# Layer 0's mixer projections as three rounded passes, query and key norms on token lanes, a band mask added by a product

## The chip, the cores and the metric

The kernel runs on one core of a Trainium2 chip as one program. The metric is the device time of one execution in microseconds. Shown is the median of three runs.

## The reference

Two blocks of two layers each, on 256 tokens of width 1024, in float32. The first block (mLSTM with neighbourhood attention, differential attention, memory cross attention, SwiGLU) hands its 256 tokens to the second, where the change lies. A layer of the second block works on 256 tokens `x` and 256 context tokens `xc`, both in layer 0 and only partly on the context in layer 1:

```python
h = rms_norm_2(x, n1) * (1 + sc1) + sh1
hc = rms_norm_2(xc, n1) * (1 + csc1) + csh1
a_b, a_c, a_h, b_v, b_g, c_q, c_k, c_v, d_q, d_k, d_v = split_proj(h @ w_in)
...
ya = short_conv_mixer(a_b, a_c, a_h, conv_a)
yb = conformer_conv(b_v, b_g, conv_b, conv_b_bias, cln_g, cln_b)
yc = window_attention(apply_rope(q_heads(c_q), cos, sin), apply_rope(kv_heads(c_k), cos, sin),
                      kv_heads(c_v), kc_c, vc_c, sink)
yd = global_attention(apply_rope(rms_norm_2(q_heads(d_q), qn_g), cos, sin),
                      apply_rope(rms_norm_2(kv_heads(d_k), kn_g), cos, sin), kv_heads(d_v), kc_d, vc_d)
x_new = x + g1 * (jnp.concatenate([ya, yb, yc, yd], axis=-1) @ w_out)
h2 = rms_norm_2(x_new, n2) * (1 + sc2) + sh2
x_new = x_new + g2 * expert_choice_ffn(h2, router, w_gate, w_up, w_down)
```

The short convolution has 3 taps, the conformer's 31, with a layer norm and silu behind; the window reaches 128 tokens to each side and takes the whole context; there are 16 experts of 32 tokens each. There are four heads of 64 for c and for d and two key heads each, so `d_q` has 256 columns and `d_k` and `d_v` 128 each. The same mixers run on the context in layer 0.

## The kernel before, in words

Each engine runs its own list of instructions, written by one function per engine, and waits on semaphores (`after`, `full`, `freed`). Weights stream through a ring of 12 slots in SBUF in the order of `weight_plan`. A projection's output lies in one of eight PSUM banks; a bank is opened again when the engine that evacuates it has freed it.

A product of the first block runs as three rounded passes (`passes`): weight and input are each split into a rounded high part and a rest, and TensorE adds high x high, low x high and high x low. ScalarE rounds a weight unit into one of four high slots (`split_through`), GpSimd subtracts to get the low part in place (`low_parts` in the changed kernel, a loop over `split_units` before). `split_units` ends before the second block: there `first2` is the first unit of `in2`, and seven raw slots and four high ones become ring slots for plain fp32 weights.

The input projection of a layer of the second block is cut into five blocks of columns, `IN2_BLOCKS`, of two weight units each, which TensorE takes in this order: b (the long convolution's `bv0`, `bv1`, `bg0`, `bg1`), d (queries `dq0`, `dq1`, key `dk0`, values `dv`), c (the same for the window), ab (`ab0`, `ab1`, `ac0`, `ac1`) and ah (`ah0`, `ah1`). In layer 0 each has 512 tokens, 256 of `x` and 256 of the context. `chunk` makes 128 output columns on partitions, eight products over the width of 1024. `queries` makes the same out of two groups of 64 columns, since its heads are not neighbours in the weight. `values2` makes values with tokens on partitions. Layer 0's b block runs in two halves: the context's tokens first (`chunk_half`, ahead of `x` being normed), then those of `x`.

The work around it in layer 0, by engine:

- ScalarE evacuates each bank, squares the queries and keys, and takes the square roots of their norms (`roots`).
- VectorE makes the 31 taps of the convolution over two channel halves of 512 columns (its first tap in line 2776, the others in line 2778), each reading two rows in SBUF, and behind them the norms and the rotary turns of queries and keys. `square_sums2` on TensorE adds the squares over the 64 lanes of a head by a product with a block matrix, which leaves each head's sum on all its 64 lanes and 512 tokens wide; VectorE takes a reciprocal of that width.
- The attention has eight units in layer 0. A unit's `scores` go to a bank, `maxima` on VectorE scales them, for the window's first units adds the band mask `bias`, and takes the row maxima; `turn` transposes the exponentials, and `turned values` follow. Between the first units TensorE makes the last chunks, `ah0` and `ah1` (`behind_unit`).
- GpSimd makes some small products for the expert router's gates (line 1692) and the short convolution (lines 1700 to 1704).
- SyncE issues the loads. The loads of a slot wait for its last reader. Behind the mixer, the weights of the out projection and then of the experts are loaded into the slots that come free.

## Time and profile before

| | |
|---|---|
| median of three runs | 2424.68 us (2417.89 to 2424.94) |
| the profiled execution | 2422.05 us, of it 2420.2 us span |
| TensorE busy | 2194.9 us, 91% |
| VectorE busy | 752.2 us, 31% |
| ScalarE busy | 634.4 us, 26% |
| GpSimd busy | 739.4 us, 31% |
| mean granted clock of TensorE | 0.959 |

The profile is one execution, seen from each engine: busy time is the time in which an instruction runs, the granted clock is TensorE's share of its full speed. An average over 2.4 ms says little on a stage of 150 us, so the stage is read by itself: which engine it waits for, instruction by instruction.

### The profile page before, as it was taken

Reading aid. Unit: us, or ns where it says so; the run is one execution under the profiler, and the core shown is the slowest. Engines: PE = TensorE matmul, PEld = TensorE weight load, DVE = VectorE, ACT = ScalarE, POOL = GpSimd, SP = SyncE. Lnnn points to the kernel's source line nnn. Section 1 sums busy time; section 2 is a strip of 40 time slices with the busy share of each in tenths; the row PEclk is TensorE's granted clock in tenths of the full one; section 3 lists DMA queues with packets and bytes.
Section 4 is the critical chain, followed back from the end, with each engine's and each line's share of the span. In section 5 each row is a group of like instructions: output and inputs, shape, how many; then the busy total and the mean of one; then the engine's idle time right before and its main releaser. Section 6 shows DMA issues by size and latency. Waiting matters only on the chain.

```text
span 2420.2 us, 32871 instructions
## 1 busy us (share of the span) xinstructions
PE 2194.9 (91%) x13382; PEld 1354.8 (56%) x13382; DVE 752.2 (31%) x1440; ACT 634.4 (26%) x925; POOL 739.4 (31%) x624
## 2 busy tenths in 40 slices
PE   7998999999799999999999999999889996888886
PEld 7876789878687898865543333333257642222221
DVE  4864220122622212377523222222147420010101
ACT  3544333434544334212512000010022420000001
POOL 7665367897283777710300000000000200000000
PEclk9999999999899999999999999999999998999997
DMA  9433759755157697441215899999962369999997
GB/s 299 140 118 126 261 199 317 244 179 178 36 182 254 208 324 241 143 177 39 86 53 209 341 427 429 429 429 428 424 232 78 134 277 423 427 428 429 429 428 307
DMA packets 151381, 635.98 MB, mean 263 GB/s; under 512 B 7816, under 2 KB 14216, under 8 KB 120920
## 3 DMA queue, kind: packets, MB, share of 16 engines
q1 hardware_dynamic: 148224, 623.78, 66.4%
q0 software_dynamic: 2608, 9.25, 1.3%
q8 instruction: 86, 1.41, 0.2%
q10 hardware_dynamic: 424, 1.22, 0.2%
q14 instruction: 39, 0.32, 0.0%
HBM read 633.17 MB, written 1.05 MB: 262 GB/s over the span
## 4 chain that ended last, share of the span: by engine, by line
PE 65%; DMA 20%; DVE 7%; ACT 3%; POOL 3%; issue 2%; SPq 1%; DVEq 0%; ACTq 0%; POOLq 0%
PE bank L1375 14%; PE bank L624 9%; PE bank L626 9%; PE bank L625 9%; DMA ring<-in_w_gate 9%; DMA ring<-in_w_up 8%; PE bank L1188 4%; PE bank L1333 3%; DMA ring<-in_w_down 3%; PE bank L847 2%; PE bank L1197 2%; PE bank L970 2%; POOL ring_r L1639 2%; PE bank L824 1%; PE bank L1205 1%
## 5 line engine op out<-in xcount | busy, mean ns | idle before, releaser
L1375 PE MATMUL bank<-ring,arena 128*32 128x512 f32 x4424 | 657.4, 630 | 120.6 <-DMA ring<-in_w_gate 53.9
L1639 POOL TENSOR_TENSOR ring_r<-ring,ring_r 128x512 fp32r<-128x512 f32 (+1 forms) x468 | 575.2, 1274 | 294.4 <-ACT ring_r L1734 265.6
L1375 PEld LDWEIGHTS bank<-ring,arena 128*32 128x32 f32 x4424 | 192.7, 115 | 560.3 <-issue 536.6
L624 PE MATMUL bank<-ring_r 128*128 128x256 f32 (+1 forms) x1504 | 463.4, 308 | 14.2 <-POOL ring_r L1639 8.6
L626 PE MATMUL bank<-xT_r,ring_r 128*128 128x256 f32 x1248 | 354.9, 284 | 0.0
L625 PE MATMUL bank<-ring_r 128*128 128x256 f32 x1104 | 312.9, 283 | 0.0
L624 PEld LDWEIGHTS bank<-ring_r 128*128 128x128 f32 x1504 | 289.8, 193 | 37.4 <-issue 18.0
L1734 ACT ACTIVATE ring_r<-ring 128x2048 fp32r<-128x2048 f32 (+1 forms) x119 | 216.7, 1827 | 289.2 <-DMA ring<-in_ffn_w_gu 141.2
L626 PEld LDWEIGHTS bank<-xT_r,ring_r 128*128 128x128 f32 x1248 | 240.1, 192 | 0.0
L625 PEld LDWEIGHTS bank<-ring_r 128*128 128x128 f32 x1104 | 211.6, 192 | 0.7 <-issue 0.5
L1668 POOL TENSOR_TENSOR arena<-const 128x1024 f32<-128x1024 f32 x6 | 12.0, 2003 | 594.8 <-DVEq L2288 525.5
L1766 ACT ACTIVATE arena<-bank 128x512 f32<-128x512 f32 (+1 forms) x144 | 83.7, 581 | 260.6 <-PE bank L836 71.9
L2256 ACT ACTIVATE arena<-bank 128x512 f32<-128x512 f32 x24 | 13.0, 594 | 489.2 <-PE bank L1375 489.2
L2969 DVE TENSOR_TENSOR x<-x,bank 128x512 f32<-128x512 f32 x80 | 52.2, 683 | 212.5 <-PE bank L1452 212.2
L1188 PE MATMUL bank<-xT,ring 128*128 128x512 f32 (+1 forms) x320 | 112.4, 509 | 3.9 <-ACTq L2204 1.9
L1639 POOL TENSOR_TENSOR spare_r<-spare,ring_r 128x512 fp32r<-128x512 f32 x76 | 100.6, 1364 | 11.9 <-ACT ring_r L1734 7.2
L1188 PEld LDWEIGHTS bank<-xT,ring 128*128 128x128 f32 x320 | 64.1, 203 | 47.8 <-issue 38.6
L2944 DVE TENSOR_TENSOR arena<-bank,arena 128x512 f32<-128x512 f32 x24 | 15.4, 685 | 234.1 <-PE bank L1375 234.1
L626 PE MATMUL bank<-ring_r 128*128 128x512 f32 x208 | 84.5, 406 | 0.0
L624 PE MATMUL bank<-ring_r,arena_r 128*128 128x512 f32 (+1 forms) x208 | 79.2, 381 | 2.2 <-POOL ring_r L1639 1.8
L1700 POOL TENSOR_TENSOR arena<-arena 128x512 f32<-128x512 f32 (+1 forms) x4 | 3.8, 952 | 246.4 <-ACTq L1772 246.2
L625 PE MATMUL bank<-ring_r,arena_r 128*128 128x512 f32 (+1 forms) x208 | 78.5, 378 | 0.0
(356 smaller groups left out, 2720.3 us busy)
## 6 DMA issues: line engine op xcount, KB each, us to landing
ring<-in_w_gate SPq DMA_DIRECT2D x52, 2048.0 KB, 17.2
ring<-in_w_up SPq DMA_DIRECT2D x52, 2048.0 KB, 17.3
ring<-in_w_down SPq DMA_DIRECT2D x40, 2048.0 KB, 18.1
ring<-in_ada_w SPq DMA_DIRECT2D x41, 1024.0 KB, 7.5
ring<-in_w_down SPq DMA_DIRECT2D x41, 1024.0 KB, 18.2
ring<-in_ffn_w_gu SPq DMA_DIRECT2D x35, 1024.0 KB, 5.6
ring<-in_w_up SPq DMA_DIRECT2D x18, 1024.0 KB, 8.7
ring<-in_w_gate SPq DMA_DIRECT2D x17, 1024.0 KB, 5.0
```

What stands on the lines that cost most here:

```text
L624: pe.matmul(dst, w_hi, v_hi, start=first, stop=False)
L625: pe.matmul(dst, w_lo, v_hi, start=False, stop=False)
L626: return pe.matmul(dst, w_hi, v_lo, start=False, stop=last)
L847: mm = pe.matmul(b[p0:p0 + dv, 256 * i:256 * i + 256], u["v"][kb][:, i * dv:(i + 1) * dv], probsT_of(u)[:, kb, :], start=(kb == 0), stop=( ...
L970: mm = pe.matmul(b[32 * j:32 * j + 32, :], scT[:, UK * h + k, :], ws[j][:, k], start=(h == 0 and k == 0), stop=(h == 1 and k == UK - 1))
L1188: mm = pe.matmul(b[:, 0:n], wb(c)[:, at:at + P], xT[:, c, 0:n], start=(c == 0), stop=(c == KC - 1))
L1333: mm = pe.matmul(b[:, :], src[:, t * P:t * P + P], wb(c), start=(c == 0), stop=(c == KC - 1))
L1375: mm = pe.matmul(dst[nb][CAP * b:CAP * b + CAP, :], src[:, c, CAP * b:CAP * b + CAP], rooms[b % G], start=bi_first, stop=bi_last)
L1639: pool.tensor_tensor(lo[:, c], whole[:, c], hi_of(u)[:, c, 0:n], ALU.subtract).then_inc(*signal("w_lo", (u, c)))
L1734: act.activation(hi_of(u)[:, 0:kc, 0:n_col], room_of(slot)[:, 0:kc, 0:n_col], ACT.Copy).then_inc(*signal("w_hi", u))
L1766: link(act.activation(dst, src, func))
L2969: dve.tensor_tensor(xs, xs, bank[bank_at][:, :], ALU.add).then_inc(m["sum_free"], 1)
```

## The change

- The units of layer 0's five blocks join `split_units`: ScalarE rounds them, GpSimd makes their low parts, and TensorE makes the chunks in three rounded passes (`split_chunk`, `split_block`). GpSimd makes the low parts of block b at the end of its list for the first block, and those of d, c, ab and ah in one piece behind the router's small products (`lows`).
- The normed input is split too. ScalarE writes the high part of the tokens of `x` (`h_hi`) straight from the bank; VectorE scales the bank in place and subtracts. For the context VectorE does both.
- In the b block the two halves stay, but the half of `x` goes over the width outermost, so that its four banks are finished together.
- The query columns of the weight are put in another order when the inputs are laid out (heads of a pair swapped), so that a query chunk is a plain chunk of 128 columns. `queries` is gone, in layer 1 too.
- In layer 0 the values are made as a chunk with tokens along the columns and turned by four transposes (`turn_values`).
- Norms, in both layers: the sums of squares have the tokens on partitions, two columns a tile of 128 tokens, so that square root and reciprocal work on 8 columns; `spread_norms` brings the result back to 64 lanes a head by products with the identity into a bank, which VectorE reads.
- The band mask is added by a product of identity and mask into the bank of the scores; VectorE's two operations for it are gone.
- The loads of the out projection wait for the last read of `ah`, since the ring's slots stay with the rounded weights until then.

```diff
-    first2 = [key[0] for key, _ in units].index("in2")
+    first2 = [key[0] for key, _ in units].index("out2")
...
+        h_hi, h_lo = ring_r[:, MEM_HI:X_HI + 1].rearrange("p s a b -> p (s a b)").rearrange("p (c n) -> p c n", c=KC), xT_r
...
+                                masked = u["mask"] is not None and kb == 0
                                 mm = pe.matmul(b[:, at:at + 256], u["q"][c][:, t * P:t * P + P], u["k"][kb][c],
-                                               start=(c == 0), stop=(c == nk - 1))
+                                               start=(c == 0), stop=(c == nk - 1 and not masked))
+                            if masked:
+                                mm = pe.matmul(b[:, at:at + 256], ident, u["mask"][:, t, :], start=False, stop=True)
...
+                def split_block(key):
+                    parts = [split_weights(key, h) for h in range(2)]
+                    def chunk_of(c, at, wait):
+                        u, hi, lo = parts[c // UK]
+                        if wait:
+                            chunk_split(u, c % UK)
+                        return hi[:, c % UK, at:at + P], lo[:, c % UK, at:at + P]
+                    return chunk_of
+                def split_chunk(name, wb, at, wait=False):
+                    key = ("c", layer, name)
+                    b = open_bank(key, LATE_BANK[name]) if name in LATE_BANK else dense_bank(key)
                     for c in range(KC):
-                        if not first and name == "bv0" and c % 2 == 0:
-                            pe.wait_ge(*after("hT_odd" if c // 2 % 2 else "hT", (layer, 0, c // 2)))
-                        mm = pe.matmul(b[:, SEQ * s:SEQ * s + SEQ], wb(c)[:, at:at + P], xT[:, c, SEQ * s:SEQ * s + SEQ],
-                                       start=(first and c == 0), stop=(not first and c == KC - 1))
-                    return mm
+                        mm = passes(b[:, :], wb(c, at, wait), (h_hi[:, c], h_lo[:, c]), c == 0, c == KC - 1)
+                    mm.then_inc(*filled_now(key))
...
+                    for i, (name, at, b) in enumerate(early):
+                        for c in range(KC):
+                            passes(b[:, SEQ:2 * SEQ], wb0(c, at - IN2_BLOCKS[0][1], i == 0), (h_hi[:, c, SEQ:2 * SEQ], h_lo[:, c, SEQ:2 * SEQ]),
+                                   c == 0, False)
                     turn_hidden(0)
-                    for name, at, b in early:
-                        chunk_half(name, b, wb0, at - IN2_BLOCKS[0][1], 0, False)\
-                            .then_inc(bank_full[fills[("c", layer, name)][0]], 1)
-                        last_fill[0] = full(("c", layer, name))
+                    for c in range(KC):
+                        if c % 2 == 0:
+                            pe.wait_ge(*after("hT_odd", (layer, 0, c // 2)))
+                        for name, at, b in early:
+                            mm = passes(b[:, 0:SEQ], wb0(c, at - IN2_BLOCKS[0][1], False), (h_hi[:, c, 0:SEQ], h_lo[:, c, 0:SEQ]), False, c == KC - 1)
+                            if c == KC - 1:
+                                mm.then_inc(bank_full[fills[("c", layer, name)][0]], 1)
+                                last_fill[0] = full(("c", layer, name))
+                    read(("in2", layer, "b"), 2)
...
+                def turn_values(name):
+                    pe.wait_ge(*after("proj", ("vT", name)))
+                    b = dense_bank(("vt", name))
+                    for t in range(4):
+                        mm = pe.transpose(b[:, P * t:P * t + P], qk[:, VT_AT[name], P * t:P * t + P], ident)
+                    mm.then_inc(*filled_now(("vt", name)))
...
-                        pe.matmul(b[:, 0:n], con("blk64"), sq[:, i, 0:n], start=True, stop=True).then_inc(*filled_now(("qss", layer, name)))
+                        for t in range(n // P):
+                            mm = pe.matmul(b[:, 2 * t:2 * t + 2], sq[:, i, P * t:P * t + P], con("blk64")[:, ::HD], start=True, stop=True)
+                        mm.then_inc(*filled_now(("qss", layer, name)))
+                def spread_norms(names):
+                    for name in names:
+                        n = n_tok if name[1] == "q" else 2 * SEQ
+                        pe.wait_ge(*after("ssq", ("root", layer, name)))
+                        b = open_bank(("rn", layer, name), SPREAD_BANK[name])
+                        for t in range(n // P):
+                            for h in range(2):
+                                one_head = qvar[:, NORM_AT[name], 2 * t + h:2 * t + h + 1].to_broadcast([P, HD])
+                                mm = pe.matmul(b[HD * h:HD * h + HD, P * t:P * t + P], one_head, ident, start=True, stop=True)
+                        mm.then_inc(*filled_now(("rn", layer, name)))
...
+                                split_chunk(f"{blk}q{i}", wb, P * i, wait=i == 0)
                         if blk == "c":
                             square_sums2(("dq0", "dq1"))
-                        chunk(blk + "k0", wb, 2 * P, 2 * SEQ)
-                        values2(blk + "v", wb, 3 * P)
+                        if layer:
+                            chunk(blk + "k0", wb, 2 * P, 2 * SEQ)
+                            values2(blk + "v", wb, 3 * P)
+                        else:
+                            split_chunk(blk + "k0", wb, 2 * P)
+                            split_chunk(blk + "v", wb, 3 * P)
+                        read(("in2", layer, blk), 2)
                         if blk == "c":
                             square_sums2(("dk0",))
+                            spread_norms(("dq0", "dq1"))
                             rotations(("cq0", "cq1"))
+                            if layer == 0:
+                                turn_values("cv")
...
-                        chunk("ab0", wb, 0)
+                        gated = chunk if layer else split_chunk
+                        if layer:
+                            chunk("ab0", wb, 0)
+                        else:
+                            split_chunk("ab0", wb, 0, wait=True)
+                        spread_norms(("dk0",))
                         rotations(("ck0", "dq0", "dq1"))
                         turn_conv()
                         rotations(("dk0",))
-                        chunk("ab1", wb, P)
+                        gated("ab1", wb, P)
                         us = block2_units(layer)
                         pe.wait_ge(*after("rope_out", ("qk", layer, "dk0")))
                         for u in us[:2]:
                             scores(u)
-                        chunk("ac0", wb, 2 * P)
-                        chunk("ac1", wb, 3 * P)
-                    elif blk == "b" and layer:
+                        gated("ac0", wb, 2 * P)
+                        gated("ac1", wb, 3 * P)
...
+                        split_chunk(f"ah{i}", wb, P * i, wait=i == 0)
...
-                return unit_at[("mem_kv", DEPTH - 1, 3, 1)] if slot == MEM_HI else unit_at[("up", DEPTH - 1, FFN // UN, 1)]
+                return unit_at[("in2", 0, "ah", 1)]
...
+            def lows(first, last):
+                for i in range(first, last):
+                    low_parts(i, split_units[i])
+            in2_at = place[unit_at[("in2", 0, "b", 0)]]
+            lows(0, in2_at + 2)
...
+                if layer == 0:
+                    lows(in2_at + 2, len(split_units))
...
+                    split_through(place[unit_at[("in2", 0, "c", 1)]])
...
+                    split_through(place[unit_at[("in2", 0, "ab", 1)]])
...
+                        dve.wait_ge(*after("hT", (layer, 0, j)))
                         for c in (2 * j, 2 * j + 1):
-                            ins = dve.tensor_scalar(xT[:, c, 0:SEQ], bank_of(key)[:, 256 * (c % 2):256 * (c % 2) + 256], gain[:, 0, c, 0:1],
-                                                    shift(layer, 0)[:, c, 0:1], ALU.mult, ALU.add)
+                            part = bank_of(key)[:, 256 * (c % 2):256 * (c % 2) + 256]
+                            ins = dve.tensor_scalar(part, part, gain[:, 0, c, 0:1], shift(layer, 0)[:, c, 0:1], ALU.mult, ALU.add)
                         link(ins)
+                        both_parts = bank_of(key)[:, :].rearrange("p (a b) -> p a b", a=2)
+                        hi, lo = (v[:, 2 * j:2 * j + 2, 0:SEQ] for v in (h_hi, h_lo))
+                        link(dve.tensor_tensor(lo, both_parts, hi, ALU.subtract))
...
+                        link(dve.tensor_scalar(qvar[:, NORM_AT[name], 0:n], bank_of(key)[:, 0:n], 1.0 / HD, EPS, ALU.mult, ALU.add))
                         drop(key)
                         done("ssq", ("qk", layer, name))
-                    for i, name in enumerate(names):
+                    for name in names:
+                        r = qvar[:, NORM_AT[name], 0:2 * (n_tok if name[1] == "q" else 2 * SEQ) // P]
+                        dve.wait_ge(*after("rstd", ("qk", layer, name)))
+                        link(dve.reciprocal(r, r))
+                        done("ssq", ("root", layer, name))
+                    for name in names:
                         n = n_tok if name[1] == "q" else 2 * SEQ
-                        dve.wait_ge(*after("rstd", ("qk", layer, name)))
-                        link(dve.reciprocal(qvar[:, i, 0:n], qvar[:, i, 0:n]))
+                        key = ("rn", layer, name)
+                        dve.wait_ge(*full(key))
                         v = qk[:, QK_AT[name], 0:n]
-                        link(dve.scalar_tensor_tensor(v, v, col("qn" if name[1] == "q" else "kn", layer), qvar[:, i, 0:n], ALU.mult, ALU.mult))
+                        link(dve.scalar_tensor_tensor(v, v, col("qn" if name[1] == "q" else "kn", layer), bank_of(key)[:, 0:n], ALU.mult, ALU.mult))
```

The order of the instructions around the change, first on TensorE (MATMUL rows, output and input by the program's names, shape, and how many follow each other). In the kernel before, the end of layer 0's c block (from the key chunk, L1188) and the ab block stand so; L1216 are the sums of squares, L1223 the rotary products, L1234 the transposes for the convolution's layer norm:

```order
L1216 MATMUL bank<-arena,const 128x512 x2
L1188 MATMUL bank<-xT,ring 128x512 x8
L1205 MATMUL bank<-ring,xT 128x128 x32
L1216 MATMUL bank<-arena,const 128x512
L1223 MATMUL bank<-arena,const 128x256 x2
L1188 MATMUL bank<-xT,ring 128x512 x8
L1223 MATMUL bank<-arena,const 128x256 x3
L1234 MATMUL bank<-const,arena 128x128 x8
L1223 MATMUL bank<-arena,const 128x256
```

The same place in the changed kernel, from the last rounded passes of `cv` to the first of `ab0`, with what each row waits for in brackets (L1240 is the sum of squares of `dk0`, L1252 the spread of `dq0` and `dq1`, L1260 the rotary products, L1229 the turn of `cv`, L628 to L630 the three passes):

```order
L630 MATMUL bank<-xT_r,ring_r 128x512
L1240 MATMUL bank<-const,arena 128x2 [waits bank_free4,sq]
L1240 MATMUL bank<-const,arena 128x2 x3
L1252 MATMUL bank<-const,arena 64x128 [waits bank_free6,ssq]
L1252 MATMUL bank<-const,arena 64x128 x7
L1252 MATMUL bank<-const,arena 64x128 [waits bank_free7,ssq]
L1260 MATMUL bank<-arena,const 128x256 [waits bank_free6,proj]
L1260 MATMUL bank<-arena,const 128x256 [waits bank_free7,proj]
L1229 MATMUL bank<-const,arena 128x128 [waits bank_free3,proj]
L628 MATMUL bank<-ring_r 128x512 [waits w_lo,bank_free2]
```

Two spreads, which wait for `ssq`, a signal of VectorE, now stand between the c block and `ab0`; before, only the sum of `dk0` and two rotary products stood there, and the queries' norms were no matter of TensorE.

On GpSimd, in the kernel before, behind the router's products (L1692) comes the short convolution of layer 0 (L1700 and on):

```order
L1692 TENSOR_TENSOR arena<-arena 128x2x32
L1692 TENSOR_TENSOR arena<-arena 128x2x16
L1700 TENSOR_TENSOR arena<-arena 128x2x256
L1701 TENSOR_SCALAR arena<-arena,cols 128x512
```

In the changed kernel (L1758 is the router, L1699 the subtraction that makes low parts, L1768 the short convolution) the low parts of eight units stand between them:

```order
L1758 TENSOR_TENSOR arena<-arena 128x2x16 [waits pool_step]
L1699 TENSOR_TENSOR spare_r<-spare,ring_r 128x512 [waits w_hi]
L1699 TENSOR_TENSOR spare_r<-spare,ring_r 128x512 x3
L1699 TENSOR_TENSOR ring_r<-ring,ring_r 128x512 [waits w_hi]
L1699 TENSOR_TENSOR ring_r<-ring,ring_r 128x512 x3
...
L1699 TENSOR_TENSOR ring_r<-ring,ring_r 128x256 [waits w_hi]
L1699 TENSOR_TENSOR ring_r<-ring,ring_r 128x256 x3
L1699 TENSOR_TENSOR spare_r<-spare,ring_r 128x256 [waits w_hi]
L1768 TENSOR_TENSOR arena<-arena 128x2x256 [waits ab_in]
```

So 24 subtractions of 512 columns and eight of 256 stand there that were not there, each group behind ScalarE's rounding (`w_hi`).

## Rows read from the trace of the kernel before

**Rows 1.** The page's head: the span of the profiled execution.

```profile
span 2420.2 us, 32871 instructions
```

**Rows 2.** Chain of waits, 1020 to 1172 us: start, us, what, instructions.

```profile
1020.54 13.81 PE bank L1149 x64
...
1050.15 13.88 PE bank L1197 x64
1064.04 7.06 PE bank L1188 x16
1071.10 7.14 PE bank L1205 x64
...
1130.79 3.65 PE bank L824 x16
...
1161.43 1.02 PE bank L836 x8
1162.46 1.87 PE bank L847 x8
1164.33 7.08 PE bank L1188 x16
```

**Rows 3.** Timeline of VectorE, 1029 to 1135 us: start, us, instructions, wait.

```profile
1029.89 2.73 DVE L2735 TENSOR_SCALAR arena<-x,rstd 128x1024 f32<-128x1024 f32 x2
...
1051.86 0.55 DVE L2776 TENSOR_SCALAR arena<-arena,cols 128x512 f32<-128x512 f32 x1 [0.15 <-DVE arena L2769]
1052.44 23.59 DVE L2778 SCALAR_TENSOR_TENSOR arena<-arena,cols 128x512 f32<-128x512 f32 x30
...
1134.62 0.42 DVE L2389 SCALAR_TENSOR_TENSOR arena<-bank,const 128x256 f32<-128x256 f32 x1 [0.25 <-DVE arena L2824]
```

**Rows 4.** Timeline of GpSimd, 990 to 1174 us, columns as in rows 3.

```profile
992.63 17.60 POOL L1639 TENSOR_TENSOR ring_r<-ring,ring_r 128x512 fp32r<-128x512 f32 x14
...
1172.22 1.18 POOL L1700 TENSOR_TENSOR arena<-arena 128x512 f32<-128x512 f32 x1 [135.90 <-ACTq L1772]
```

**Rows 5.** By stretch (rounded passes): us, PE busy (records), granted clock, DMA share, GB/s.

```profile
990.00:1020.00 30.00, 30.00 (x130) 1.00 0.17 66
925.00:945.00 20.00, 20.00 (x173) 1.00 0.67 213
```

**Rows 6.** Timeline of TensorE, two pieces behind the d block.

```profile
1081.52 0.95 PE L1259 MATMUL bank<-col,arena 128*128 128x8 f32 x8
1082.33 0.60 PE L1262 MATMUL bank<-arena,const 128*128 128x16 f32 x4
```

**Rows 7.** Timeline of ScalarE: one rounding of two units, an evacuation, a table load.

```profile
986.64 3.72 ACT L1734 ACTIVATE ring_r<-ring 128x2048 fp32r<-128x2048 f32 x2 [5.08 <-PE bank L626]
...
1043.28 0.60 ACT L1766 ACTIVATE arena<-bank 128x512 f32<-128x512 f32 x1 [2.85 <-PE bank L1149]
1044.06 1.28 ACT L2137 ACT_TABLE_LOAD   x1 [0.17 <-ACT arena L1766]
```

**Rows 8.** One line's instructions: shortest, median, longest ns; first and last start.

```profile
L2497 DVE SCALAR_TENSOR_TENSOR arena<-arena,cols x4: 485/1384/1391, 81.5 to 85.8; 128x256 f32<-128x256 f32 x4
...
L1639 POOL TENSOR_TENSOR ring_r<-ring,ring_r x8: 1291/1566/1987, 73.0 to 84.0; 128x512 fp32r<-128x512 f32 x8
...
L2686 DVE SCALAR_TENSOR_TENSOR xT<-x x2: 2098/2184/2270, 960.1 to 962.1; 128x1024 f32<-128x1024 f32 x2
...
L2725 DVE SCALAR_TENSOR_TENSOR arena<-x x1: 1224/1224/1224, 1026.4 to 1026.4; 128x1024 f32<-128x1024 f32 x1
...
L2495 DVE TENSOR_SCALAR arena<-arena,cols x8: 336/348/16478, 39.4 to 90.9; 128x256 f32<-128x256 f32 x8
```

**Rows 9.** Timeline of TensorE in layer 1: a rotation behind a wait, the chunk after it.

```profile
1854.94 1.22 PE L1223 MATMUL bank<-arena,const 128*128 128x256 f32 x2 [3.16 <-DVEq L2288]
1855.95 6.10 PE L1188 MATMUL bank<-xT,ring 128*128 128x256 f32 x16
```

**Rows 10.** By stretch: us, PE, PEld, DVE, ACT, POOL busy, then as rows 5.

```profile
1856.00:1858.00 2.00, 2.00 (x6) 1.64 (x5) 1.56 (x5) 0.00 (x0) 0.00 (x0) 0.50 0.00 0
```

More of the change, by code:

```diff
@@ L349, in build @@
         sq = area(0, 2, 2 * SEQ)
[L350 removed]
+        qvar = area(1024, 3, 2 * 4)
         rtmp = area(2048, 2, SEQ)
@@ L1189, in chunk @@
                     mm.then_inc(*filled_now(("c", layer, name)))
-                def queries(name, wb, j):
-                    b = dense_bank(("c", layer, name))
-                    for c in range(KC):
-                        for v in range(2):
-                            at = HD * (2 * v + j)
-                            mm = pe.matmul(b[HD * v:HD * v + HD, 0:n_tok], wb(c)[:, at:at + HD], xT[:, c, 0:n_tok],
-                                           start=(c == 0), stop=(c == KC - 1))
-                    mm.then_inc(*filled_now(("c", layer, name)))
                 def values2(name, wb, at):
@@ L2046, in _ @@
                 else:
-                    roots(n0 + 2, follow_blocks(("down", layer, 0), ("down", layer, 1)))
+                    roots(n0 + 2, lambda short: split_through(place[unit_at[("in2", 0, "b", 1)]]))
             if stop:
@@ L2121, in _ @@
                 else:
-                    for j in (0, 2):
+                    for j in range(4):
                         key = ("h", layer, 0, j)
```

91 lines of the change are left out of this document (59 added, 32 removed).

## The prediction

> **What bounds the kernel now.** The page's span is 2420.2 us [rows 1]; the profiled execution took 2422.05 us, so 1.85 lie around the span. The change touches the two mixers of the second block, so I took the chain of waits from 1020 to 1223 us, layer 0's mixer. Nearly every piece there is TensorE: each half of the b block about 13.81 us, two queries 13.88, a key chunk 7.06, a value block 7.14, up to the last ah chunk, which ends at 1171.4 [rows 2]. The second view is VectorE in the same stretch: the 31 taps of two channel halves run from 1051.86 to 1100.4, the query and key norms follow, and at 1134.62 the attention's maxima begin [rows 3]. TensorE is the bound, with VectorE a few microseconds behind it. GpSimd, the third view, ends its subtractions at 1010 and idles 135.90 us before the short convolution [rows 4].
>
> **TensorE's work.** An fp32 product of 512 columns is two records, 7.06 / 8 = 0.88 us [rows 2]. A rounded pass of 512 columns takes 30.00 / 130 = 0.231, one of 256 columns 20.00 / 173 = 0.116 [rows 5], so three passes are 0.69 and 0.35. A chunk of eight goes from about 6.95 to 5.54. Sums up to the last ah chunk: b block 27.6 to 22.2, -5.4; four queries 27.8 to 22.2, -5.6; eight chunks -11.2; two value blocks -1.2, with a turn of eight records each (1.0, as the attention's turn [rows 2]). Added: the norms' spread, 3 x 16 records; eight tiny products took 0.95 [rows 6], with the tail taken off about 1.6 a name, 4.8 (half of it, 2.4, if two 64-column halves run side by side as those of the queries do: 13.88 / 64 a record against 7.06 / 16). The mask adds eight fp32 products of 256 columns at 13.81 / 32 = 0.43, 3.5. The sums of squares come out even (24 tiny records for three products of 0.88). Net -15.1 if nobody waits.
>
> **Who waits.** The early half starts at 1020.5 as before, since the b weights are rounded behind the down projection: their slots come free as it is read, and GpSimd's eight subtractions, 1.26 each, follow its last at 1010 [rows 4]. It ends at 1031.6; the rows to be turned come from VectorE at 1032.6 [rows 3]. The first two pieces now need ScalarE (1.0), then two VectorE operations and a subtraction (2.0) behind a turn of 0.5, where before the two engines shared them: the products start about 1036.5 and end at 1047.6. I add 1.5 for the lower clock behind a gap of 2 us (below): 1049.1, a microsecond ahead of before. But the four banks now fill together. Two evacuations, a table load of 1.28 and two sigmoids, each 0.60 with 0.17 behind it [rows 7], and VectorE's product follow, so the taps start at 1054.4, not 1051.86. TensorE goes on: d block 22.2, gate rows 3.4 (eight records), a wait of about 3 because ScalarE rounds the ab weights (3.72 for two units [rows 7]) before it frees the bank, the small products of the gate rows 1.2 [rows 6] and dv's turn 0.9, two queries 11.1, sums 1.6, key and values 11.1: it reaches dk0's sum at 1103.6. That product waits for the bank of dq0's sum, which VectorE frees only behind the taps, 0.6 after their end.
>
> **The taps against GpSimd.** Without company two times 24.3 us [rows 3] would end at 1103.0, and TensorE would hardly wait. But GpSimd now makes the low parts of blocks c and ab in just this time: 16 subtractions behind ScalarE's roundings at about 1055 and 1072. Both engines read two operands from SBUF. What that costs is seen in the first block: taps of 256 columns that take 485 ns took 1384 while GpSimd's subtractions ran, these stretching to 1566; a square of 1024 columns took 2184 ns there, against 1224 later in the kernel [rows 8]. In all, an operation takes its own time and about 0.93 us more, and one passes per subtraction. Sixteen taps lose 0.93 each, 14.9: the taps end at 1117.9. The bounds: nothing, if these rows were another wait; 16 x 1.26 = 20.2, if every subtraction held a tap wholly. I take the rows, which are of the same operations.
>
> The Trainium skill (SBUF — State Buffer, "Who interferes with whom") says that GpSimd's only port pair is VectorE's second one, taken as an exclusive lock: a VectorE operation with two SBUF inputs and a GpSimd one that reads SBUF block each other fully. The trace agrees that they do; by whole operations the sum would have the 20.2 above and come out 5 us later than I forecast, while rows 8 show 0.93 a tap.
>
> So TensorE stands from 1103.6 to 1118.5, 14.9 us. Behind that, up to the end of ah1: 0.8 and 3.2 for the sum and two spreads, the rotations 2.6 (twelve records of 256 columns at 0.216, half of a 512-column record) and three turns of eight records (the convolution's, the normed rows', cv's) 2.8, dk0's spread 1.6, six chunks 33.2, four masked scores 10.7 (1.82 and 0.86 each), two turns and one set of values 3.9 [rows 2, 6]: 58.8. A bank that VectorE frees adds 0.7, and the clock 3.2: behind a wait of 3.16 us a chunk of 256 columns in layer 1 took 6.10, where 16 records at 0.216 are 3.45 [rows 9], and its granted clock was 0.50, the lower level [rows 10]; the rotation ahead of it lost 0.6. 1118.5 + 62.7 = 1181.2 against 1171.4: +9.8. The rest of the attention, the out projection and the experts keep order and durations and move along.
>
> **Edits at nothing.** ScalarE's ten roundings, some 17 us (eight of 1.86, two of half the width), lie in its waits for banks, but for the 3 us above. The experts' first weights could be late, since the slots of the out projection now come free only with the ah block. But the loads before also waited for reads of this mixer, and the out projection stands behind all eight units of the attention. Layer 1 gets no passes. Its norms lose the reciprocals and its masked maxima two operations, but the spread of dk0 stands behind ab0 on TensorE, and the four masks cost 3.4 there; the 3.16 wait and its slow clock should go [rows 9]. I take -2, between +2 and -6 (the wait and the slow clock wholly regained).
>
> **Sum.** +9.8 - 2 = +7.8: 2429.9 against the profiled 2422.05. The median of the three runs, 2424.68, is 2.6 above that execution, which would make it 2432.5; I name 2432.
>
> **Rivals.** *The engines do not hold each other.* Then the taps end at 1103.0, TensorE passes almost without a wait or a slow clock, and ah1 ends 59.5 behind 1103.6, at 1163.1: -8.3 and -2, 2412 on the profiled execution, 2414 on the median. For it speaks that GpSimd's own pace hardly changes in rows 8; against it, that four taps of one line tripled only in that company. It decides where a subtraction costs a tap under 0.3 us. *Gain and loss cancel*: 0.7 a subtraction, the spread at half price, layer 1 at -4: 3.7 and 2.4 and 2 less, 2424. *Starvation*: a one-input tap took 16.48 us between subtractions [rows 8]. If the first tap meets GpSimd's row, which would start only some 0.4 us behind it at 1055, 13 us come on top: 2445. *Late weights for the experts*: one load of 1 MB that lands 10 us behind would add as much; the least likely.
>
> **How the numbers follow.** The forecast (2425 to 2441, by the bounds of spread, clock and full blocking) 0.50; no collision 0.21; cancelling 0.19; starvation 0.07; late weights 0.03. A measurement of this kernel tells about 0.3%, 7.3 us, from no change. The forecast's sum lies just outside that bound, so of its 0.50 some 0.37 are slower, 0.12 same, 0.01 faster; cancelling is 0.15 same and 0.04 faster. Faster 0.26, same 0.27, slower 0.47. The range runs from the no-collision case to starvation, 2412 to 2445.
>
> **What would show it.** Taps (now all alike at 0.75) in two kinds, some 16 of them near 1.7 us, with GpSimd's subtractions beside them from 1055 and 1072; the last tap near 1118; TensorE idle some 15 us at dk0's sum or the first spread, released by VectorE, and a lower granted clock behind it; the last ah chunk's end near 1181; in layer 1 no wait of 3 us at the rotation. If all taps stay at 0.75, the collision fails and the kernel is faster. If TensorE waits for the low parts themselves, GpSimd is late, which I don't expect. If the last chunk is late but the end is not, something behind it gives the time back.

## The result and the profile after

The changed kernel takes 2428.26 us in the median of 20 runs (2421.59 to 2443.61), the kernel before 2420.26 of 20 in the same session (2412.86 to 2425.91): a ratio of 1.0036, 95% interval 1.0024 to 1.0048. It is slower, by 8 to 9 us. The profiled execution took 2431.74, of it 2429.9 span, 9.7 more than [rows 1].

VectorE's timeline in layer 0's mixer, the part that answers to [rows 3]:

```profile
1055.17 0.69 DVE L2862 TENSOR_TENSOR arena<-arena 128x512 f32<-128x512 f32 x1 [9.45 <-ACTq L1840]
1056.09 0.69 DVE L2862 TENSOR_TENSOR arena<-arena 128x512 f32<-128x512 f32 x1 [0.22 <-DVE arena L2862]
1056.93 0.55 DVE L2869 TENSOR_SCALAR arena<-arena,cols 128x512 f32<-128x512 f32 x1
1057.52 38.06 DVE L2871 SCALAR_TENSOR_TENSOR arena<-arena,cols 128x512 f32<-128x512 f32 x30
1095.73 0.55 DVE L2869 TENSOR_SCALAR arena<-arena,cols 128x512 f32<-128x512 f32 x1 [0.15 <-DVE arena L2871]
1096.32 23.59 DVE L2871 SCALAR_TENSOR_TENSOR arena<-arena,cols 128x512 f32<-128x512 f32 x30
1120.13 0.17 DVE L2892 TENSOR_SCALAR arena<-bank 128x8 f32<-128x8 f32 x1 [0.22 <-DVE arena L2871]
```

and GpSimd's, which answers to [rows 4]:

```profile
1057.98 13.36 POOL L1699 TENSOR_TENSOR ring_r<-ring,ring_r 128x512 fp32r<-128x512 f32 x8 [8.66 <-ACT ring_r L1802]
1077.73 13.37 POOL L1699 TENSOR_TENSOR ring_r<-ring,ring_r 128x512 fp32r<-128x512 f32 x8 [6.40 <-ACT ring_r L1802]
```

The same 30 taps take 23.59 us in the second channel half and 38.06 in the first, where GpSimd makes the low parts of c and of ab. The chain of waits tells the taps one by one (start, us): two behind each other in company, two alone.

```profile
1058.31 1.69 DVE arena L2871
1060.02 1.68 DVE arena L2871
...
1071.92 0.76 DVE arena L2871
1072.71 0.77 DVE arena L2871
```

Sixteen taps take 1.65 to 1.69, the others 0.76. GpSimd's subtractions take 13.36 / 8 = 1.67 there, 1.26 alone [rows 4]: the two engines move at one pace, a tap and a subtraction in turn. TensorE's timeline around the norms, with the wait that this makes, and the first two masked units' scores (L829 scores, L832 masks; one unit of two in [rows 2] had 3.65 / 2):

```profile
1081.17 1.24 PE L1309 MATMUL bank<-col,arena 128*128 128x8 f32 x8 [2.87 <-ACTq L1835]
...
1120.50 1.84 PE L1240 MATMUL bank<-const,arena 128*128 128x2 f32 x8 [10.18 <-DVEq L2377]
1122.27 3.68 PE L1252 MATMUL bank<-const,arena 128*64 128x128 f32 x32
...
1142.93 0.70 PE L829 MATMUL bank<-arena 64*128 64x256 f32 x2
1143.56 0.70 PE L832 MATMUL bank<-const 128*128 128x256 f32 x2
1144.18 1.13 PE L829 MATMUL bank<-arena 64*128 64x256 f32 x4
...
1149.87 0.50 PE L628 MATMUL bank<-ring_r 128*128 128x512 f32 x1
```

TensorE stands 10.18 us at dk0's sum, released by VectorE. Behind each wait the granted clock (the column behind TensorE's busy time and its records) falls towards its lower level, 0.50; by stretch, the first behind the 2.87 wait, the last behind the 10.18:

```profile
1083.00:1089.00 6.00, 6.00 (x19) 0.53 0.00 0
1089.00:1097.00 8.00, 8.00 (x36) 1.00 0.00 1
1121.00:1133.00 12.00, 11.78 (x70) 0.78 0.01 1
```

To compare stages, here is the time in each profile from the turn of layer 0's rows to the first product of its out projection, the same in layer 1, and the ratio of the timed runs to the kernel before of the same session. The part of a program ahead of the turn, the first block, begins the turn anywhere from 1028 to 1048 us from one profile to the next, so a single profile's span says less than the stages. Each stage is one execution too. Layer 1's program is the same in the changed kernel, e1, e2, e4, e10, e11 and e12, and takes 143.6 to 144.8 in six of them and 151.6 in the seventh. The early half of the b block stands ahead of the turn: with the turn's own start it takes 13.8 us before (1020.38 to 1034.19) and 12.3 in the changed kernel (1023.40 to 1035.75), a saving that the table leaves out.

| kernel | layer 0, us | layer 1, us | ratio, 95% interval |
|---|---|---|---|
| before | 189.3 | 144.5 | 1 |
| changed | 200.8 | 144.8 | 1.0036, 1.0024 to 1.0048 |
| e1 tiny subtractions | 186.1 | 144.0 | 0.9977, 0.9957 to 0.9997 |
| e2 wide subtractions | 201.6 | 144.0 | 1.0033, 1.0011 to 1.0054 |
| e3 mask on VectorE | 196.5 | 141.5 | 1.0007, 0.9994 to 1.0021 |
| e7 mask alone, on the kernel before | 195.6 | 147.1 | 1.0020, 0.9998 to 1.0041 |
| e4 ab0, ab1 into the wait | 216.4 | 144.3 | 1.0080, 1.0061 to 1.0099 |
| e6 pairs of banks, both layers | 195.6 | 157.3 | 1.0086, 1.0058 to 1.0114 |
| e12 pairs of banks, layer 0 | 194.8 | 143.9 | 1.0034, 1.0009 to 1.0059 |
| e10 norms between taps | 194.5 | 151.6 | 1.0038, 1.0013 to 1.0064 |
| e11 low parts on VectorE | 194.4 | 143.6 | 1.0005, 0.9980 to 1.0029 |
| e13 = e11 + e3 | 190.3 | 142.4 | 1.0007, 0.9989 to 1.0025 |
| e14 = e13 + e12 | 182.5 | 141.1 | 0.9973, 0.9958 to 0.9989 |
| e15 = e14 + e10 | 185.4 | 141.5 | 0.9994, 0.9976 to 1.0011 |

Cut at the first masked scores, layer 0's time is 96.5 + 92.7 before, 107.2 + 93.6 in the changed kernel, 92.5 + 93.6 in e1, 107.2 + 89.3 in e3 and 96.5 + 99.1 in e7. So the company of the taps costs ahead of the scores, and the mask behind their start, each without touching the other part.

### The profile page after: what moved, and what is told of

Its sections match the earlier page's. It is cut to its first block, busy times and chain, and to the rows that moved or that the text cites. A ratio compares the mean times of both kernels' runs of the same rounds, so it can differ in the third digit from the quotient of the medians.

```text
span 2429.9 us, 33151 instructions
## 1 busy us (share of the span) xinstructions
PE 2183.4 (90%) x13482; PEld 1379.5 (57%) x13482; DVE 745.7 (31%) x1432; ACT 651.0 (27%) x941; POOL 791.9 (33%) x664
## 4 chain that ended last, share of the span: by engine, by line
PE 63%; DMA 19%; DVE 9%; POOL 2%; ACT 2%; issue 2%; SPq 1%; DVEq 0%; ACTq 0%; POOLq 0%
PE bank L1434 14%; PE bank L628 10%; PE bank L630 10%; PE bank L629 10%; DMA ring<-in_w_up 9%; DMA ring<-in_w_gate 7%; PE bank L1392 3%; DMA ring<-in_w_down 3%; PE bank L1213 2%; DVE arena L2871 2%; PE bank L854 2%; PE bank L829 2%; PE bank L977 2%; POOL ring_r L1699 1%; PE bank L1511 1%
## 5 line engine op out<-in xcount | busy, mean ns | idle before, releaser
L1434 PE MATMUL bank<-ring,arena 128*32 128x512 f32 x4424 | 648.3, 624 | 129.2 <-DMA ring<-in_w_gate 55.4
L1699 POOL TENSOR_TENSOR ring_r<-ring,ring_r 128x512 fp32r<-128x512 f32 (+1 forms) x500 | 619.6, 1280 | 345.1 <-ACT ring_r L1802 316.5
L628 PE MATMUL bank<-ring_r 128*128 128x256 f32 (+1 forms) x1680 | 528.4, 315 | 14.8 <-POOL ring_r L1699 7.6
L630 PE MATMUL bank<-xT_r,ring_r 128*128 128x256 f32 (+1 forms) x1424 | 419.0, 294 | 0.0
L629 PE MATMUL bank<-ring_r 128*128 128x256 f32 (+1 forms) x1256 | 367.6, 293 | 0.0
L628 PEld LDWEIGHTS bank<-ring_r 128*128 128x128 f32 x1680 | 324.5, 193 | 43.5 <-issue 17.7
L1802 ACT ACTIVATE ring_r<-ring 128x2048 fp32r<-128x2048 f32 (+1 forms) x127 | 230.9, 1826 | 298.5 <-PE bank L630 142.6
L630 PEld LDWEIGHTS bank<-xT_r,ring_r 128*128 128x128 f32 x1424 | 275.1, 193 | 4.9
L629 PEld LDWEIGHTS bank<-ring_r 128*128 128x128 f32 x1256 | 241.9, 193 | 4.7 <-issue 0.5
L1699 POOL TENSOR_TENSOR spare_r<-spare,ring_r 128x512 fp32r<-128x512 f32 (+1 forms) x84 | 108.6, 1328 | 12.0 <-ACT ring_r L1802 7.2
L2871 DVE SCALAR_TENSOR_TENSOR arena<-arena,cols 128x512 f32<-128x512 f32 (+1 forms) x120 | 88.7, 739 | 4.3
L630 PE MATMUL bank<-ring_r 128*128 128x512 f32 x208 | 83.9, 403 | 0.0
L628 PE MATMUL bank<-ring_r,arena_r 128*128 128x512 f32 (+1 forms) x208 | 79.2, 381 | 2.2 <-POOL ring_r L1699 1.8
L854 PE MATMUL bank<-arena 128*64 128x256 f32 (+1 forms) x272 | 69.2, 392 | 7.6 <-DVEq L2377 7.6
```

The source lines that it names most:

```text
L628: pe.matmul(dst, w_hi, v_hi, start=first, stop=False)
L629: pe.matmul(dst, w_lo, v_hi, start=False, stop=False)
L630: return pe.matmul(dst, w_hi, v_lo, start=False, stop=last)
L854: mm = pe.matmul(b[p0:p0 + dv, 256 * i:256 * i + 256], u["v"][kb][:, i * dv:(i + 1) * dv], probsT_of(u)[:, kb, :], start=(kb == 0), stop=( ...
L1434: mm = pe.matmul(dst[nb][CAP * b:CAP * b + CAP, :], src[:, c, CAP * b:CAP * b + CAP], rooms[b % G], start=bi_first, stop=bi_last)
L1699: pool.tensor_tensor(lo[:, c], whole[:, c], hi_of(u)[:, c, 0:n], ALU.subtract).then_inc(*signal("w_lo", (u, c)))
```

## The experiments

**What the taps' company costs.** e1 cuts the sixteen subtractions to 16 columns and lets TensorE multiply by the high part instead of the low one, so that as many products run and what the low parts add is left out:

```diff
+                m = 16 if in2_at + 4 <= i < in2_at + 8 else n
...
-                    pool.tensor_tensor(lo[:, c], whole[:, c], hi_of(u)[:, c, 0:n], ALU.subtract).then_inc(*signal("w_lo", (u, c)))
+                    pool.tensor_tensor(lo[:, c, 0:m], whole[:, c, 0:m], hi_of(u)[:, c, 0:m], ALU.subtract).then_inc(*signal("w_lo", (u, c)))
...
+                        if key[2] in ("c", "ab"):
+                            lo = hi
```

> The changed kernel, with GpSimd's 16 subtractions for blocks c and ab cut to 16 columns each (their low parts are left out: TensorE multiplies by the high part in their place, so as many passes run). If GpSimd's subtractions hold VectorE's taps and these hold TensorE, all 62 taps take 0.76 us, the last one ends 14 to 15 us earlier than in the changed kernel, TensorE's wait of 10.2 at dk0's sum is gone, and the kernel takes 2428.3 - 12 = about 2416 (10 of the wait and some 2 of clock behind it), a ratio of 0.998 to the kernel before. If the tap's length has another cause, or TensorE is slow by its own work (masks, spreads, clock), it stays at 2426 to 2430.

VectorE's first tap half in e1, then TensorE at dk0's sum:

```profile
1066.59 23.75 DVE L2874 SCALAR_TENSOR_TENSOR arena<-arena,cols 128x512 f32<-128x512 f32 x30
```

```profile
1118.69 0.40 PE L630 MATMUL bank<-xT_r,ring_r 128*128 128x512 f32 x1
1118.93 0.95 PE L1242 MATMUL bank<-const,arena 128*128 128x2 f32 x8
1119.80 1.97 PE L1254 MATMUL bank<-const,arena 128*64 128x128 f32 x32
```

38.06 went to 23.75, the wait is gone, and the spreads behind it run at the full clock (1.97 for what took 3.68). Layer 0 is 14.7 us shorter and the ratio 0.0059 lower, 14 us. This is the whole loss and more: without the company the kernel is faster than the one before, with an interval that ends just below 1.

e2 makes one subtraction of 2048 columns of four of 512:

```diff
...
+                    pool.tensor_tensor(lo, whole, hi_of(u)[:, 0:kc, 0:n], ALU.subtract).then_inc(S["w_lo"], kc)
```

> The changed kernel, with one subtraction of 2048 columns a unit for c and ab, in place of four of 512: the same bytes in 4 pieces instead of 16. If a tap waits for what is left of a whole subtraction and one passes between two, four taps lose about 5.0 - 0.35 = 4.7 each, 18.6 in all against 14.5 now: 2432. If each subtraction costs a tap 0.93 whatever its length, four lose 3.7 in all, the taps end 10.8 earlier and TensorE hardly waits: 2417. If the two engines share what they both need by bytes, the sum of the losses stays near 14.5 with more than 16 taps a little longer: 2428.

GpSimd's timeline and, from the chain of waits, three taps behind each other in e2:

```profile
1048.73 9.75 POOL L1701 TENSOR_TENSOR ring_r<-ring,ring_r 128x2048 fp32r<-128x2048 f32 x2 [7.13 <-ACT ring_r L1807]
```

```profile
1048.99 5.02 DVE arena L2876
1054.04 5.00 DVE arena L2876
1059.07 0.76 DVE arena L2876
```

Four taps take 4.9 to 5.0, and the 30 take 40.46 instead of 23.59: 16.9 lost, 4.2 a tap. So a tap waits for a whole subtraction, of 512 columns or of 2048, and the fixed 0.93 a piece is refuted. The loss is 0.90 beside a subtraction of 1.26 (alone), and 4.2 beside one of 9.75 / 2 = 4.87, a time in company; the long one was not run alone, so how much a pair overlaps is not shown. The Trainium skill (SBUF — State Buffer, "Who interferes with whom") says that a VectorE instruction with two SBUF inputs contends with a GpSimd one that reads SBUF, and calls their shared pair of ports an exclusive lock. e2 agrees: the four taps beside the long subtractions last 4.9 to 5.0, as long as these. The time, 1.0033 and 0.8 more in layer 0, doesn't tell e2 from the change, but it excludes the 2417 that a fixed loss would have given.

e11 leaves these subtractions to VectorE, in front of its taps 6 and 26:

```diff
+                        if layer + i == 0 and j in (6, 26):
...
+                                dve.wait_ge(*after("w_hi", u))
+                                for c in range(UK):
+                                    ins = dve.tensor_tensor(lo[:, c], whole[:, c], hi_of(u)[:, c], ALU.subtract)
...
```

> The changed kernel, with the 16 subtractions for blocks c and ab made by VectorE itself in front of two taps, GpSimd doing none of them. VectorE's subtraction of 512 columns out of a bank took 0.69, so 16 are 11.5 us, against the 14.5 that the taps lose to GpSimd's. If the two engines shut each other out, the taps of the second half end some 3 us earlier though VectorE has more to do: ratio 1.0024. If the taps were slow for another reason, they stay slow and 11.5 come on top: 1.008.

VectorE in e11:

```profile
1067.99 3.90 DVE L2880 SCALAR_TENSOR_TENSOR arena<-arena,cols 128x512 f32<-128x512 f32 x5
1071.93 4.91 DVE L2878 TENSOR_TENSOR ring_r<-ring,ring_r 128x512 fp32r<-128x512 f32 x8
1076.75 15.71 DVE L2880 SCALAR_TENSOR_TENSOR arena<-arena,cols 128x512 f32<-128x512 f32 x20
```

Eight subtractions take 4.91, sixteen 9.8: VectorE does GpSimd's work in less time than it loses to it (14.5). All taps follow each other at 0.79, as they do alone, TensorE's wait at dk0's sum is 5.61, and layer 0 is 6.4 shorter. The ratio, 1.0005 (0.9980 to 1.0029), is lower than the changed kernel's, but the two intervals overlap a little; the rows carry this one.

**What the mask costs.** e3 gives it back to VectorE; e7 takes the mask alone over into the kernel before.

```diff
-                                       keys=256 * len(tok), size=1024, mask=con("winmask").rearrange("p (t k) -> p t k", t=2)
+                                       keys=256 * len(tok), size=1024, bias=con("winmask").rearrange("p (t k) -> p t k", t=2)
```

> The changed kernel, with the band mask added by VectorE again (the rest as changed). The masked units' scores take TensorE 3.5 us a unit in the changed kernel against 1.8 before; eight such units, four in each layer. If TensorE binds there, some 1.6 a unit come back, 13 in all: 2415. If VectorE then holds the first units (two more operations for each half of a unit, 0.4 to 0.5 each), half of it: 2422. If the mask's products fill time in which TensorE waits anyway, nothing: 2428.

> The kernel before, with the band mask added by a product of identity and mask as in the change, and nothing else of it. The prediction had 0.86 us a unit for the two products more; the changed kernel's trace shows 1.68, 13.4 for eight units. If TensorE ends last in both attention stretches, this kernel is 7 to 13 us slower than before: ratio 1.003 to 1.0055. If VectorE's two operations less give as much back, 1.000.

In e3 the scores of two units are one row again:

```profile
1146.70 3.72 PE L829 MATMUL bank<-arena 64*128 64x256 f32 x16
```

In the changed kernel the two units take 1149.87 - 1142.93 = 6.94. Only 4.3 of four units' 6.6 come back in layer 0 and 3.3 in layer 1; that VectorE's two operations, which return, take the rest is argued and not shown. By the ratio it is 7 us. In e7 the same product adds 6.3 in layer 0 and 2.6 in layer 1 to the kernel before; by its ratio some 5, with an interval that just takes in zero. Rows of both directions agree: the mask is worth 5 to 9 us of the change, and what VectorE saves by it doesn't pay for it.

Why a mask product costs twice its own time can be read from TensorE's timeline of the kernel before:

```profile
1121.16 1.46 PE L1223 MATMUL bank<-arena,const 128*128 128x256 f32 x6
1122.46 1.04 PE L1234 MATMUL bank<-const,arena 128*128 128x128 f32 x8
...
1130.72 3.72 PE L824 MATMUL bank<-arena 64*128 64x256 f32 x16
1134.37 14.00 PE L1188 MATMUL bank<-xT,ring 128*128 128x512 f32 x32
...
1199.90 1.13 PE L824 MATMUL bank<-arena 64*128 64x256 f32 x4
1200.96 0.66 PE L836 MATMUL bank<-const,xT 128*128 128x128 f32 x4
```

From start to start, sixteen score records take 3.65 and four take 1.06: 0.216 a record, and 0.20 once for each run of them. The six rotary records (L1223), which stand between other products of 128 rows, take 1.30, 0.217 each, which leaves no such 0.20. Two masked units are 24 records in nine runs of changing shape, by this count 24 x 0.216 + 9 x 0.20 = 6.98, and 6.94 were measured. So the mask's records cost what they should, and the changes between products of 64 and of 128 rows cost as much again; no run changes the shape alone.

**What stands behind the taps.** e4 puts ab0 and ab1 into TensorE's wait:

```diff
                             split_chunk("ab0", wb, 0, wait=True)
+                            split_chunk("ab1", wb, P)
+                            square_sums2(("dk0",))
+                            spread_norms(("dq0", "dq1"))
+                            rotations(("cq0", "cq1"))
+                            turn_values("cv")
```

> The changed kernel, with the chunks ab0 and ab1 of layer 0 (5.6 us each) put ahead of dk0's sum, the spreads of dq0 and dq1 and the first rotations on TensorE (cv's turn in another bank). If TensorE stands 10.2 us at dk0's sum only because VectorE's taps end late, these chunks fill the wait, the clock doesn't fall behind it, and the kernel takes 2428.3 - 10 to 13 = 2415 to 2418, faster than before. If what stands behind the taps on VectorE (norms, rotations, the conv's layer norm) is a chain of its own that TensorE waits for all the same, the wait moves to the scores and 2425 to 2428 remain.

It was a miss. TensorE's timeline and ScalarE's in e4:

```profile
1118.96 0.79 PE L628 MATMUL bank<-ring_r 128*128 128x512 f32 x1 [12.39 <-ACTq L1840]
```

```profile
1116.97 0.21 ACT L2238 ACTIVATE arena<-arena 128x8 f32<-128x8 f32 x1 [20.55 <-DVEq L2379]
1117.38 0.21 ACT L2238 ACTIVATE arena<-arena 128x8 f32<-128x8 f32 x1 [0.20 <-DVEq L2379]
1117.50 0.58 ACT L1839 ACTIVATE arena<-bank 128x512 f32<-128x512 f32 x1
1118.27 0.60 ACT L1839 ACTIVATE arena<-bank 128x512 f32<-128x512 f32 x1 [0.19 <-ACT arena L1839]
```

ab0 needs cv's bank, and ScalarE evacuates cv only behind the square roots of dq0 and dq1, for which it waits 20.55 us until VectorE is through with its taps. The wait that I saw hid a second one on ScalarE's queue, as long; and the chunks then ran behind it in 14.06 us, at first at the lower clock (0.79 in the mean of 1119 to 1133), in front of the spreads for which VectorE waited 16.90.

e6 starts the taps earlier, by two pairs of banks; e12 is the same with layer 1 left alone and the second half's input made in front of the seventh tap:

```diff
+                    for pair in (early[0::2], early[1::2]):
...
-                        for name, at, b in early:
+                            for name, at, b in pair:
```

> The changed kernel, with layer 0's b block made in two pairs of banks, the ones of the first channel half (bv0, bg0) ahead of the others, and ScalarE and VectorE following in that order. The first tap then starts some 5 us earlier (about 16 us behind the turn of the rows instead of 21). If VectorE's chain (taps, then norms and rotations) is what ends last up to the first scores, these 5 us come back whole, since TensorE waits 10.2 there: ratio to before 1.0036 - 0.0021 = 1.0015. If TensorE's own work ends last, nothing: 1.0036.

> The first try at pairs of banks again, with layer 1 left as in the change and VectorE making the second half's input in front of the seventh tap, so that ScalarE's square of dq1 isn't held back. If the early start of the taps comes back one to one in layer 0 and layer 1's loss there was the edit's own, ratio 1.0015 to before (5 us under the changed kernel); if TensorE's other work ends last, 1.0036.

In both the first tap starts 14.8 us behind the turn's start instead of 21.2, and layer 0 became 5.2 and 6.0 shorter. In e6 layer 1 lost 12.5, by my edit: VectorE scaled the second half of layer 1's rows only behind a whole half of taps, and TensorE waited for them:

```profile
1820.91 4.34 PE L1214 MATMUL bank<-xT,ring 128*128 128x256 f32 x10 [10.28 <-DVEq L2377]
```

e12 has no such loss, but its ratio of 1.0034 shows none of the gain either; 1.0015 was expected and lies in the interval. By the rows of e12 the taps' earlier start, 6.4, comes back nearly whole in layer 0 (in e6 TensorE waits 11.08 for ScalarE ahead of the c block instead of 2.87, which blurs it); in the time of the whole kernel it is not shown.

e10 takes the norms' mean squares and reciprocals between the taps of the second half:

```diff
+                        if (layer, i) == (0, 1):
+                            if j == 8:
+                                dve.wait_ge(*full(("gbc", layer, 0, seqs - 1, 1)))
+                                mean_squares(("dq0", "dq1"))
+                            elif j == 10:
+                                root_parts(("dq0", "dq1"))
...
```

> The changed kernel, with the mean squares and reciprocals of dq0, dq1 and dk0 taken by VectorE between taps of the second channel half (in front of taps 8, 10, 22 and 25) instead of behind all taps, and on TensorE the rotations of the c queries put behind ab0 and the spread of dk0. TensorE then finds dq0's bank free and needn't wait 10.2 at dk0's sum; VectorE's chain behind the taps loses its three waits (7 us in all) and some operations. If that wait and that chain are what the taps cost, 8 to 12 us come back: ratio 0.9987 to 1.0003. If VectorE's rotations behind the taps hold the scores all the same, 3 at most: 1.0024.

No wait at dk0's sum is left and layer 0 is 6.3 shorter, less than the 8 to 12 expected. But layer 1, whose program is the same, took 151.6. There TensorE waits 1.45 us before the first masked scores (1.09 in the changed kernel) and then runs at the lower clock; by stretch in e10:

```profile
1872.00:1877.00 5.00, 4.35 (x23) 1.00 0.02 5
1878.00:1884.00 6.00, 6.00 (x14) 0.59 0.00 0
1884.00:1890.00 6.00, 6.00 (x12) 0.50 0.00 0
```

The two units' scores took 1889.64 - 1877.80 = 11.84 instead of 6.94 there in the changed kernel. The ratio, 1.0038, has no gain. Whether a move of a few microseconds in layer 0 makes this fall of the clock likelier, or it was this execution's chance, was not settled.

**Together.**

> Two edits that each helped, together: VectorE makes the low parts of c and ab itself, and the band mask is VectorE's again. If TensorE's attention and VectorE's taps are two stretches one behind the other, the two gains add up (0.3% each): ratio 0.9975, some 6 us faster than before. If VectorE is the engine that ends last in both, the mask's operations eat half: 0.999.

> The same two edits and the pairs of banks in layer 0. If the taps' start counts one to one, 5 us more come back: ratio 0.9955. If TensorE no longer waits at dk0's sum by then, less: 0.997.

> The same three edits and the norms between the taps. Layer 0's mixer should be the shortest of all, 5 us under the kernel with three edits (the norms gave 6 in layer 0 when alone): ratio 0.9935 if what layer 1 lost beside the norms was chance; 0.996 or more if it lies in the edit.

In layer 0's stage the gains add up: 10.5 for e13 (6.4 and 4.3 alone), 18.3 for e14 (6.0 more alone). In e14 TensorE no longer waits at dk0's sum, the case for which 0.997 was expected. e14 beats both kernels, 0.9973 with an interval below 1. e13's ratio, 1.0007, is no better than that of e11 or e3 alone, so its sum is shown by the rows only. e15 is slower than e14 by 2.9 in layer 0 and 0.0021 in the ratio, though the two intervals overlap. VectorE's timeline in e15:

```profile
1088.31 5.47 DVE L2929 SCALAR_TENSOR_TENSOR arena<-arena,cols 128x512 f32<-128x512 f32 x7
1099.30 0.17 DVE L2892 TENSOR_SCALAR arena<-bank 128x8 f32<-128x8 f32 x1 [5.52 <-PE bank L1241]
```

With the taps started earlier, the mean squares at the eighth tap come before TensorE has dq0's sum: the taps wait 5.52 for it. A place in a queue that fitted one schedule needn't fit the next.

## Why the prediction was right

The forecast was 2432, slower, by taps that GpSimd holds; measured are 2428.26 and a ratio that would make 2433 of the 2424.68 it started from. By its steps, in the profile; the changed kernel's b block began 3.0 later (1023.40 against 1020.38 in TensorE's timeline), before any product that the change touches:

- *TensorE's work up to the taps.* Forecast for the first tap's operation was 1054.4, with the 3.0 1057.4; measured 1056.93. Right.
- *The taps against GpSimd.* 14.9 forecast, 38.06 - 23.59 = 14.5 measured, sixteen taps in company as said, none starved. The size came from the right rows; what they were taken for, 0.93 a piece and not a whole subtraction, was wrong (e2), and it was luck that the subtractions here are as long as those of the rows.
- *TensorE's wait* was 10.2, not 14.9. TensorE came to dk0's sum 3.7 later than forecast, near 1110.3: I had the wait of 2.87 for ScalarE, but not the clock at 0.53 behind it, which made the small products and the two queries of c 2.9 longer than their sum. This cost nothing, since VectorE ends last there: the end of the wait, 1120.5 against 1121.5, was right.
- *From there to the last ah chunk* 63.9 measured (1120.50 to 1184.4) and 62.7 forecast, out of two errors: the mask's products cost 1.65 a unit instead of 0.86, 3.2 in four units, and the spread of dk0 1.0 instead of 1.6, with less lost to the clock. This is the mis-sized term: eight products at 0.43 made 0.86 a unit, measured were 6.6 / 4 = 1.65; the changes between products of 64 and of 128 rows were put at nothing.
- *Layer 0's end*: +9.8 forecast; 1184.4 - 1171.4 - 3.0 = +10.0.
- *Layer 1*: -2 forecast, +0.3 in the stage: 86.0 to 83.5 up to the first scores, 58.5 to 61.4 from there. The wait of 3.16 and the slow chunk [rows 9] went as said, but the masks cost TensorE twice the 3.4 that I set against them (e3 gives 3.3 back even with VectorE's operations).
- *The experts' weights* were not late: from layer 0's out projection to layer 1's turn 552.1, against 552.5 before.
- *Behind it* 3.2 came back that no step had: products that only keep TensorE awake while the router's choice is made, before the last experts, ran at the lower clock in the kernel before and at the full one in the changed kernel. The two rows, of before and of the changed kernel:

```profile
1955.08 5.24 PE L1307 MATMUL bank<-const 128*128 128x512 f32 x6
```

```profile
1967.23 2.82 PE L1366 MATMUL bank<-const 128*128 128x512 f32 x6
```

From layer 1's out projection to the last experts' first product, the profiles show 50.2, 51.9 or some 53.4. Of the nine kernels with the mask's product six show 50.2 (the changed kernel, e1, e2, e4, e11, e12), e6 and e7 51.9, e10 53.5; of the five with VectorE's mask four show 53.4 to 53.5, and e15 50.2. So it may go with how layer 1 runs, and with that with the mask; with one execution of each kernel this stays open.

So 3.0 + 10.0 - 0.4 + 0.3 - 3.2 make the 9.7 of the spans. The -0.4 is the stretch between the two layers. That the total came so near is in part luck: the 3.0 ahead and the 3.2 behind stood in no step and nearly cancel, layer 1 was missed by 2.3, and the 2428.26 lies under the forecast since the kernel before took 2420.26 in the same session and not 2424.68. Of the rivals, "the engines do not hold each other" is what e1 makes true: its 2414 of 2424.68 is a ratio of 0.9956, measured 0.9977, with the mask's error in it. The change loses 14 us to the company (e1) and some 7 to the mask (e3), and is 8.7 slower: so the rest of it, the passes and the norms, saves about 12. No run takes this rest alone, but the rows bear it out: against the kernel before, e1 comes to the first scores 4.0 earlier, e3 takes 3.4 less from there and 3.0 less in layer 1, and the early half of the b block saves 1.5.

## What to carry to other kernels

Before work is moved to an engine that idles, look at which busy engine works on the same operands beside it: here GpSimd was free for 136 us, and each subtraction there cost VectorE more (0.90) than doing it itself (0.61). A wait that ends last can cover another one as long; to fill it, follow what the filler needs through each in-order queue first (e4). And a product "for nothing" between others of another shape is priced by a row in which the two alternate, not by its own duration.

## What the runs showed of the hardware

- A VectorE operation with two SBUF inputs waited for a whole GpSimd subtraction: 5.02 us beside one of 2048 columns (4.87 in company), 1.68 beside one of 512 columns (1.26 alone), 0.76 alone.
- Products of 128 rows between products of 64 rows: eight mask records added 3.3 us to sixteen score records, 0.41 each against 3.65 / 16 = 0.23 in a run of equals; the rows make it 0.216 a record and 0.20 a change of shape.
- After a wait of 1.45 us the granted clock was 0.59 and then 0.50, the lower of its two levels, over 12 us (e10, layer 1), after one of 1.09 at the same place 1.00 (the changed kernel); one execution of each.
